# A decoder block on eight cores: normalisation tiles placed between attention tasks, and activations grouped by function

## The chip, the cores and the metric

The kernel runs on all 8 cores of one Trainium2 chip, each core with its own half of one sequence; the cores exchange nothing. A core has TensorE (PE, matrix products), ScalarE (ACT, activation functions by table), VectorE (DVE, elementwise work), GpSimd (POOL; here it issues the weight loads and does a few elementwise products) and SyncE (SP; it issues other loads and stores). Each engine runs its own instructions in program order and waits on semaphores for the others. The metric is device time in microseconds of the slowest core.

## What is computed

One layer of a block with two branches, for 4 sequences of 4096 rows and 1024 columns:

```python
h = _rmsnorm(x, norm_g[l])
proj = jnp.einsum('bsd,dn->bsn', h, w_in[l])
a_u, a_v, a_gate, b_qkv, b_gate, g_a, g_b = jnp.split(proj, split_pts, axis=-1)
# branch A: chunked causal gMLP; gelu and layernorm of v, then W_s v + b within 128-row chunks
ya = _gmlp_sgu(a_u, a_v, a_ws[l], a_bs[l], a_ln_g[l], a_ln_b[l]) * jax.nn.silu(a_gate)
ya = jnp.einsum('bsc,cd->bsd', ya, w_oa[l])
# branch B: windowed attention, (window, dilation) = (128, 1), (512, 4), (2048, 16); q and k are RMS-normalised
yb = _dilated_mixture(qkv, b_qn_g[l], b_kn_g[l]).reshape(bsz, seq, B_WIDTH)
yb = jnp.einsum('bsc,cd->bsd', yb * jax.nn.silu(b_gate), w_ob[l])
merged = jax.nn.sigmoid(g_a) * ya + jax.nn.sigmoid(g_b) * yb
x = x + jnp.einsum('bsd,de->bse', merged, w_out[l])
```

A core computes 2048 rows of output. For keys and values of the windows it also needs the 2048 rows before its own (the halo; zeros on the cores with the first half).

## The kernel before

The program records operations through a small helper: `c.op(engine, ...)` (L86) and `c.dma` (L102) look at the buffers that an operation reads and writes and set semaphore waits, one `Buf` a dependency. Engines therefore run in the order in which the Python code calls them. `Pipe.submit(s1, s2, lag)` (L183) calls a task's first half at once, then those second halves whose lag has passed, first in first out; `flush` calls the rest. Buffers come from `FreeList` pools; PSUM is 8 banks. `mm_group` (L283) is a chain of matrix products over 8 blocks of the 1024 columns, so nearly all products have line L285.

The stages:

1. *Prologue* (`p0_task`, L330 to L368): 32 row tiles of 128 rows, the core's own 16 (`xo`) and then the 16 of the halo (`xh`). For each, SP loads `xt` (six buffers), ScalarE squares and sums, and takes Ln and Exp to form the reciprocal root (L342 to L346), VectorE scales it into `hb` (L348), TensorE transposes 8 blocks (L358), VectorE copies them into `hTo` (own) or `hTh` (halo) (L360). `hTo` and `hTh` are one `Buf` each. Ahead of it VectorE and TensorE build `WT` and `cst` of the gMLP from the loads `aws` and `bsb` (L308 to L328). POOL issues weight loads into a ring of 8 (`wr`), three for each attention step.
2. *Attention* (L407 to L508): 4 head pairs, each with 3 steps (dilations 1, 4 and 16). A step is query tasks (4 of 512 columns), key tasks of the halo (1, 1 or 4) and of the own rows (4), value tasks (`v_s1`, 128-column products), and 8 window tasks of two blocks (`att`). A query or key task (`qk_task`, L380) is 8 products, a square on ScalarE (L387), one more product (L394), Ln and Exp (L396, L398) and a scaling on VectorE (L401). A window task is score products (L471), Exp (L475), masks on VectorE (L481), value products (L493) and a sum into `acc` (L502 on ScalarE in the first step, L504 on VectorE in the others).
3. *Gate of a head pair* (`fin`, L509 to L538): 4 times 8 products and tanh (L519) in the first half; in the second, sg (L524), Ln, Ln, Exp (L526 to L528) of the sums in `acc`, and three VectorE operations into `ybT`. With lag 1, tanh of a quarter and Ln/Exp of the quarter before alternate on ScalarE, and tanh and Ln/Exp lie in different activation tables.
4. *gMLP part A1* (`a1_task`, L552 to L595): 16 tiles. First half: 16 products with `Wv`, two Gelu (L561), two statistics (L563), their sum (L566), Ln and Exp (L567, L569), the normalised `vn` (L570). Second half, one task later: 8 products with `WT` (L580) and 8 VectorE operations into `sT` (L585).
5. *A2, C1 and the output* (from L597): the other products of both branches, the merge and the output projection.

## Time and profile before

| | us |
|---|---|
| median of 3 runs (lowest, highest) | 1278.38 (1208.54, 1315.12) |
| the profiled execution | 1207.13 |
| its span, slowest core (fastest core) | 1205.4 (1195.6) |
| busy in the span: TensorE, ScalarE, VectorE | 980.7 (81%), 627.9 (52%), 578.7 (48%) |
| activation table loads in the gates, L519 and L526 | 12 and 12 of 1.283 each |
| activation table loads in A1, L561 and L567 | 16 and 16 of 1.283 each |
| chain that ended last: TensorE, ScalarE, VectorE, DMA | 63%, 13%, 10%, 6% |

Times are those of the slowest core, core 7. A busy share is an average over stages whose limits differ. In the timeline a row is a stretch of like instructions: start, length, engine, line, operation, output<-input, count; in brackets stands the idle time before it and who ended it.

### The profile page before, as it was taken

What the parts mean: (1) busy time and instruction counts of PE and PEld (TensorE: products, weight loads), DVE (VectorE), ACT (ScalarE), POOL (GpSimd) and SP (SyncE); (2) the same over time, 40 slices, a digit from 0 to 9 for tenths busy, and PEclk for the clock granted to TensorE, in tenths of its full rate; (3) what the DMA queues carried; (4) which work ended last, traced back from release to release, by engine and by line L of the source; (5) the groups of instructions that cost most, each with busy time, mean ns of one, the idle gap of its engine ahead of it and who ended that gap; (6) DMA issues with size and microseconds to landing.
All of it is one profiled execution on the core that took longest, in us unless ns stands there. A gap on an engine that the chain in (4) does not pass through costs nothing.

```text
span 1205.4 us, 21241 instructions; the slowest of 8 cores (1195.6 to 1205.4 us)
## 1 busy us (share of the span) xinstructions
PE 980.7 (81%) x7264; PEld 554.8 (46%) x7264; DVE 578.7 (48%) x905; ACT 627.9 (52%) x1062; POOL 168.5 (14%) x162
## 2 busy tenths in 40 slices
PE   2359989689986899868898356458999899999998
PEld 1245657356473664736656122223444334444443
DVE  4693464644656456554565455555433112222233
ACT  3677775877758777587774754543333111111100
POOL 4000000000000000000001000003454334333200
PEclk9999999899897999989898687988999899999999
DMA  9962111122120220110005200001432865433077
GB/s 224 258 195 27 20 18 19 10 28 23 15 19 10 28 27 10 19 18 10 2 1 81 26 1 0 1 1 19 35 35 18 99 64 54 39 31 31 33 259 268
DMA packets 101624, 62.58 MB, mean 52 GB/s; under 512 B 88720, under 2 KB 92816, under 8 KB 101520
## 3 DMA queue, kind: packets, MB, share of 16 engines
q0 software_dynamic: 91728, 26.61, 22.6%
q1 hardware_dynamic: 7488, 26.23, 6.4%
q10 hardware_dynamic: 2304, 8.39, 2.2%
q8 instruction: 60, 0.98, 0.3%
q14 instruction: 44, 0.36, 0.1%
HBM read 79.44 MB, written 8.39 MB: 73 GB/s over the span
## 4 chain that ended last, share of the span: by engine, by line
PE 63%; ACT 13%; DVE 10%; issue 7%; DMA 6%; DVEq 0%; POOL 0%; ACTq 0%; SPq 0%; POOLq 0%
PE pb L285 56%; ACT E L475 4%; PE pb L493 3%; DVE sT L585 3%; DMA xt<-xo 3%; PE pb L394 2%; DVE sta L563 2%; DVE acc L504 2%; ACT L567 2%; PE pb L471 2%; DMA wr<-w_in 1%; DMA wout<-w_out 1%; ACT L526 1%; DVE E L481 1%; ACT vg L561 1%
## 5 line engine op out<-in xcount | busy, mean ns | idle before, releaser
L285 PE MATMUL pb<-hTo,wr 128*128 128x512 bf16 x1920 | 452.8, 389 | 9.8 <-DMA wr<-w_in 9.8
L285 PEld LDWEIGHTS pb<-hTo,wr 128*128 128x128 bf16 x1920 | 190.2, 100 | 239.9 <-issue 32.1
L109 POOL DMA_DIRECT2D wr<-w_in x72 | 63.9, 893 | 508.2 <-PE pb L394 330.1
L475 ACT ACTIVATE E<-pb 128x512 bf16<-128x512 f32 x192 | 111.9, 598 | 21.2 <-PE pb L471 9.8
L481 DVE TENSOR_TENSOR E<-E,cbf 128x512 bf16<-128x512 bf16 x192 | 81.6, 425 | 59.5 <-ACT E L475 49.5
L493 PE MATMUL pb<-E,Vaug 128*128 128x128 bf16 x768 | 69.3, 243 | 47.6 <-ACT E L475 27.2
L285 PE MATMUL pb<-wr,hTo 128*128 128x128 bf16 x1536 | 104.0, 221 | 0.0
L401 DVE SCALAR_TENSOR_TENSOR kT<-pb,cf,lr 128x512 bf16<-128x512 f32 (+1 forms) x72 | 71.7, 996 | 60.7 <-PE pb L394 37.7
L674 DVE SCALAR_TENSOR_TENSOR m<-ta,pb 128x512 f32<-128x512 f32 x32 | 22.0, 688 | 160.0 <-PE pb L285 160.0
L285 PEld LDWEIGHTS pb<-wr,hTo 128*128 128x128 bf16 x1536 | 96.4, 120 | 0.9
L387 ACT ACTIVATE sq<-pb 128x512 bf16<-128x512 f32 (+1 forms) x120 | 70.2, 585 | 33.8 <-PE pb L285 30.8
L667 ACT ACTIVATE ta<-pb 128x512 f32<-128x512 f32 x32 | 19.1, 597 | 127.8 <-PE pb L285 127.8
L493 PEld LDWEIGHTS pb<-E,Vaug 128*128 128x128 bf16 x768 | 54.3, 109 | 65.6 <-issue 60.1
L396 ACT ACTIVATE lr<-pb,cf 128x512 f32<-128x512 f32 (+1 forms) x120 | 80.9, 674 | 4.0 <-PE pb L394 3.8
L398 ACT ACTIVATE lr<-lr 128x512 f32<-128x512 f32 (+1 forms) x120 | 74.6, 622 | 11.0
L401 DVE SCALAR_TENSOR_TENSOR qT<-pb,cf,lr 128x512 bf16<-128x512 f32 x48 | 47.5, 990 | 57.4 <-PE pb L394 34.3
L580 PE MATMUL pb<-WT,vn 128*128 128x128 bf16 x128 | 12.2, 252 | 75.6 <-DVE vn L570 67.6
L622 POOL TENSOR_TENSOR gu<-gu,sT 128x512 f32<-128x512 f32 x32 | 40.5, 1264 | 224.5 <-DVE sT L585 168.6
L285 PE MATMUL pb<-Wv,hTo 128*128 128x512 bf16 x256 | 71.6, 444 | 0.0
L504 DVE TENSOR_TENSOR acc<-pb,acc 128x512 f32<-128x512 f32 x64 | 68.2, 1066 | 4.0 <-PE pb L493 2.7
L394 PE MATMUL pb<-sq,cbf 128*128 128x512 bf16 (+1 forms) x120 | 45.7, 381 | 29.5 <-ACT sq L387 29.5
L358 PE MATMUL pb<-cbf,hb 128*128 128x128 bf16 x256 | 32.4, 306 | 41.0 <-DVE hb L348 41.0
(72 smaller groups left out, 1184.6 us busy)
## 6 DMA issues: line engine op xcount, KB each, us to landing
wr<-w_in POOLq DMA_DIRECT2D x72, 256.0 KB, 5.2
xt<-xo SPq DMA_DIRECT2D x16, 512.0 KB, 12.5
xt<-xh SPq DMA_DIRECT2D x16, 512.0 KB, 7.0
xf<-xo ACTq DMA_DIRECT2D x16, 512.0 KB, 5.6
out<-ot SPq DMA_DIRECT2D x16, 512.0 KB, 5.2
Wv<-w_in POOLq DMA_DIRECT2D x2, 1024.0 KB, 8.6
wr<-w_oa POOLq DMA_DIRECT2D x8, 256.0 KB, 6.0
wout<-w_out POOLq DMA_DIRECT2D x2, 1024.0 KB, 14.1
```

Source lines behind the costliest of these rows:

```text
L109: eng.h.dma_start(out=out, in_=in_, **kw).then_inc(owner.dsem, 16)
L285: c.op(PE, lambda kc=kc: tn.matmul(ps, lhs_fn(kc), rhs_fn(kc), start=(kc == 0), stop=(kc == nk - 1)), reads=reads, writes=[pbuf], inc=(kc ...
L387: c.op(ACT, lambda: sc.activation(sq[:, 0:n], ps[:, 0:n], AF.Square), reads=[b_ps], writes=[b_sq])
L394: c.op(PE, lambda: tn.matmul(ps2[:, 0:n], bdones, sq[:, 0:n], start=True, stop=True), reads=[b_sq, b_cb], writes=[b_ps2])
L396: c.op(ACT, lambda: sc.activation(lr[:, 0:n], ps2[:, 0:n], AF.Ln, bias=eps64_c, scale=1.0), reads=[b_ps2, b_cf], writes=[b_lr])
L398: c.op(ACT, lambda: sc.activation(lr[:, 0:n], lr[:, 0:n], AF.Exp, scale=-0.5), reads=[b_lr], writes=[b_lr])
L401: c.op(DVE, lambda: ve.scalar_tensor_tensor(dst, pv_, gcol, rv_, ALU.mult, ALU.mult), reads=[b_ps, b_lr, b_cf], writes=[dstB])
L475: c.op(ACT, lambda: sc.activation(E[:, h].rearrange("p b c q -> p (b c q)"), sb[h][0][:], AF.Exp, scale=8.0), reads=[sb[h][1]], writes=[b_E])
L481: c.op(DVE, lambda: ve.tensor_tensor(ev, ev, mk.rearrange("p (h x) -> p h x", h=2), ALU.mult), reads=[b_E, b_cb], writes=[b_E])
L493: c.op(PE, lambda: tn.matmul(po[:, o_:o_ + 128], Vaug[:, blk, h, :], E[:, h, bi, pc, :], start=(pc == 0), stop=(pc == 1)), reads=[b_V, b_E ...
L504: c.op(DVE, lambda: ve.tensor_tensor(av, ov, av, ALU.add), reads=[b_po, b_acc], writes=[b_acc])
L622: c.op(POOL, lambda: gp.tensor_tensor(gu[:], gu[:], sT[:, j, tsl], ALU.mult), reads=[b_gu, b_sT], writes=[b_gu])
```

## The change

- The own tiles are no longer all done before attention. After each four of them comes one query task of the first step, which needs these four alone: `hTo` now has one `Buf` for 512 rows, `hTh` one for each 128 rows. The halo tiles run from the last to the first: one before the first key task, three among the remaining tasks of step one (one after each four), eleven among those of step two (one after each two), one after it. Prologue tasks have lag 2; `xt` has four buffers instead of six, `hb` four instead of three.
- The attention's buffers are laid out beside those of the prologue, since both now live at once. `WT` and `cst` are built after the attention, in front of A1, with loads of `aws` and `bsb` issued there.
- In a head pair's gate the four first halves come first, then the four second halves (`tg` has four buffers).
- In A1 the tiles go in groups of four: first halves of a group, then one Ln and one Exp for the four tiles of the group before, then the second halves of that group. `vg` has eight buffers. The normalised `vn` has moved into the second half.

The number and shapes of the other instructions stay as they were. The core of the diff:

```diff
-    hTo, b_hTo, off = ar.alloc("hTo", [128, 8, T], BF16, off)
+    hTo, _b_unused, off = ar.alloc("hTo", [128, 8, T], BF16, off)
+    b_hTo = [Buf(f"hTo{g}") for g in range(4)]
...
+    b_hTh = [Buf(f"hTh{i}") for i in range(NCH)]
...
-    xt_pool, off = mkpool("xt", 6, [128, D], F32, off)
+    xt_pool, off = mkpool("xt", 4, [128, D], F32, off)
...
-    hb_pool, off = mkpool("hb", 3, [128, D], BF16, off)
+    hb_pool, off = mkpool("hb", 4, [128, D], BF16, off)
...
-        pipe.submit(s1, s2, lag=1)
-
-    for ci in range(2 * NCH):
-        p0_task(ci)
-    pipe.flush()
...
+        return lambda: pipe.submit(s1, s2, lag=2)
...
+    own = [p0_task(ci, False) for ci in range(NCH)]
+    halo = {hc: p0_task(hc, True) for hc in range(NCH)}
+    t00 = step_tasks(0, 0)
+    for g in range(4):
+        for ci in range(4 * g, 4 * g + 4):
+            own[ci]()
+        pipe.flush()
+        t00[g]()
+    halo[15]()
+    pipe.flush()
+    pend_halo = [14, 13, 12]
+    for i, t in enumerate(t00[4:]):
+        t()
+        if i % 4 == 3 and pend_halo:
+            halo[pend_halo.pop(0)]()
...
+    pend_halo = list(range(11, -1, -1))
+    for i, t in enumerate(step_tasks(0, 1)):
+        t()
+        if i % 2 == 1 and pend_halo:
+            halo[pend_halo.pop(0)]()
...
+    def fin_tasks(hp):
...
+    def a1_ln(G):
+        st, b_st = A1S[G]["st"]
+        c.op(ACT, lambda: sc.activation(st[:, 48:52], st[:, ssl(57, 4, 2)], AF.Ln, bias=eps_c, scale=1.0),
+             reads=[b_st, b_cf], writes=[b_st])
+        c.op(ACT, lambda: sc.activation(st[:, 52:56], st[:, 48:52], AF.Exp, scale=-0.5), reads=[b_st], writes=[b_st])
...
+    for tc in range(4):
+        a1_s1(tc)
+    for G in range(1, 4):
+        for tc in range(4 * G, 4 * G + 4):
+            a1_s1(tc)
+        a1_ln(G - 1)
+        for tc in range(4 * (G - 1), 4 * G):
+            a1_s2(tc)
+    a1_ln(3)
+    for tc in range(12, 16):
+        a1_s2(tc)
```

How instructions stand now. First ScalarE at the second four of own tiles, in the changed program (L323, L325, L327: square, Ln and Exp of a tile; L360, L369, L371: square, Ln and Exp of a query task):

```order
L323 ACTIVATE junk_74,st_33_79<-xt_27_73 128x1024
L325 ACTIVATE st_33_79<-st_33_79,cf_44 128x1
L327 ACTIVATE st_33_79<-st_33_79 128x1
L360 ACTIVATE sq_16_60<-pb 128x512
L323 ACTIVATE junk_74,st_34_80<-xt_24_70 128x1024
L325 ACTIVATE st_34_80<-st_34_80,cf_44 128x1
L327 ACTIVATE st_34_80<-st_34_80 128x1
L369 ACTIVATE lr_19_63<-pb,cf_44 128x512
L371 ACTIVATE lr_19_63<-lr_19_63 128x512
L323 ACTIVATE junk_74,st_35_81<-xt_25_71 128x1024
```

Before, tiles followed each other here and the first L387 (the square of a query) stood behind the last tile of the halo; now a query's square stands between the last tile of one group and the first of the next, its Ln and Exp one tile later.

ScalarE at the end of the first head pair, before (L519 tanh; L526 to L528 Ln, Ln, Exp; L387 the next pair's first square):

```order
L519 ACTIVATE tg_46_945<-pb 128x512
L519 ACTIVATE tg_47_946<-pb 128x512
L526 ACTIVATE ty_50_949<-acc_941 64x512
L527 ACTIVATE ty_50_949<-acc_941 64x512
L528 ACTIVATE ty_50_949<-ty_50_949 128x512
L519 ACTIVATE tg_46_945<-pb 128x512
...
L528 ACTIVATE ty_50_949<-ty_50_949 128x512
L387 ACTIVATE sq_18_62<-pb 128x512
L526 ACTIVATE ty_51_950<-acc_941 64x512
L527 ACTIVATE ty_51_950<-acc_941 64x512
L528 ACTIVATE ty_51_950<-ty_51_950 128x512
L387 ACTIVATE sq_19_63<-pb 128x512
```

and the same place in the changed program (L499 tanh; L509 to L511; L360):

```order
L499 ACTIVATE tg_40_86<-pb 128x512
L499 ACTIVATE tg_41_87<-pb 128x512
L499 ACTIVATE tg_42_88<-pb 128x512
L499 ACTIVATE tg_43_89<-pb 128x512
L509 ACTIVATE ty_46_92<-acc_82 64x512
...
L509 ACTIVATE ty_47_93<-acc_82 64x512
L510 ACTIVATE ty_47_93<-acc_82 64x512
L511 ACTIVATE ty_47_93<-ty_47_93 128x512
L360 ACTIVATE sq_16_60<-pb 128x512
L360 ACTIVATE sq_17_61<-pb 128x512
```

The tanh now stand together, and the next pair's first square has moved from before the fourth Ln, Ln, Exp to behind it.

TensorE in A1, before (products with Wv, 16 a tile; products with WT, 8 a tile):

```order
L285 MATMUL pb<-Wv_9555,hTo_48 128x512 x32
L580 MATMUL pb<-WT_45,vn_56_9564 128x128 x8
L285 MATMUL pb<-Wv_9555,hTo_48 128x512 x16
L580 MATMUL pb<-WT_45,vn_57_9565 128x128 x8
L285 MATMUL pb<-Wv_9555,hTo_48 128x512 x16
```

and in the changed program, with the column sums of `WT` (L587) now just ahead:

```order
L587 MATMUL pb<-WT_9469,cbf_43 128x128 x4
L284 MATMUL pb<-Wv_9450,hTo_46 128x512 x128
L634 MATMUL pb<-WT_9469,vn_54_9461 128x128 x8
L634 MATMUL pb<-WT_9469,vn_55_9462 128x128 x8
L634 MATMUL pb<-WT_9469,vn_54_9461 128x128 x8
L634 MATMUL pb<-WT_9469,vn_55_9462 128x128 x8
L284 MATMUL pb<-Wv_9450,hTo_46 128x512 x64
```

Where one tile's Wv products and one tile's WT products alternated, 64 Wv products (128 at the start) now stand between sets of 32 WT products, and the WT products of the last eight tiles stand together at the end.

## Rows read from the trace of the kernel before

**Rows 1.** Stretches: PE, PEld, DVE, ACT, POOL busy, clock, DMA share, GB/s

```profile
0.00:88.80 88.80, 34.36 (x267) 25.97 (x268) 62.55 (x77) 52.56 (x129) 14.79 (x14) 1.00 0.93 230
96.80:163.40 66.60, 58.68 (x664) 40.70 (x663) 34.20 (x54) 51.81 (x93) 5.25 (x6) 0.95 0.25 25
```

**Rows 2.** Timeline of ScalarE, two neighbouring tiles in the prologue

```profile
34.21 1.06 ACT L342 ACTIVATE junk<-xt 128x1024 bf16<-128x1024 f32 x1
...
35.99 1.06 ACT L342 ACTIVATE junk<-xt 128x1024 bf16<-128x1024 f32 x1
```

**Rows 3.** Timeline of VectorE in the prologue, fourth own copy and last tile

```profile
26.26 0.68 DVE L360 COPY hTo<-pb 128x1024 bf16<-128x1024 bf16 x1
...
85.55 1.27 DVE L348 SCALAR_TENSOR_TENSOR hb<-xt,st,gbc 128x1024 bf16<-128x1024 f32 x1
...
88.15 0.69 DVE L360 COPY hTh<-pb 128x1024 bf16<-128x1024 bf16 x1 [0.73 <-PE pb L358]
```

**Rows 4.** Timeline of TensorE, first attention products and first halo keys

```profile
87.78 5.09 PE L285 MATMUL pb<-hTo,wr 128*128 128x512 bf16 x16
...
96.80 0.61 PE L285 MATMUL pb<-hTh,wr 128*128 128x128 bf16 x8
```

**Rows 5.** DMA issues by line: count, KB each, median us to landing

```profile
xt<-xo SPq DMA_DIRECT2D x16, 512.0 KB, 12.5
```

**Rows 6.** DMA issues from 9.1 to 9.6 us: the first weight

```profile
wr<-w_in POOLq DMA_DIRECT2D x1, 256.0 KB, 17.1
```

**Rows 7.** Timeline of ScalarE, two neighbouring key tasks of step one

```profile
103.62 0.60 ACT L387 ACTIVATE sq<-pb 128x512 bf16<-128x512 f32 x1
...
105.56 0.60 ACT L387 ACTIVATE sq<-pb 128x512 bf16<-128x512 f32 x1
```

**Rows 8.** Timeline of VectorE, window tasks of step two

```profile
158.05 0.96 DVE L481 TENSOR_TENSOR E<-E,cbf 128x512 bf16<-128x512 bf16 x2
...
159.92 0.94 DVE L481 TENSOR_TENSOR E<-E,cbf 128x512 bf16<-128x512 bf16 x2
```

**Rows 9.** Timeline of TensorE behind the first head pair's gate

```profile
236.32 0.59 PE L394 MATMUL pb<-sq,cbf 128*128 128x512 bf16 x1 [9.59 <-ACT sq L387]
```

**Rows 10.** Timeline of ScalarE at the same place

```profile
235.50 0.58 ACT L387 ACTIVATE sq<-pb 128x512 bf16<-128x512 f32 x1
...
238.08 0.58 ACT L387 ACTIVATE sq<-pb 128x512 bf16<-128x512 f32 x1
```

**Rows 11.** Timeline of VectorE, last quarter of the last head pair's gate

```profile
678.58 0.68 DVE L524 SCALAR_TENSOR_TENSOR sg<-tg,pb 128x512 f32<-128x512 f32 x1
...
680.75 0.69 DVE L533 SCALAR_TENSOR_TENSOR ybT<-ty,sg 128x512 bf16<-128x512 f32 x1
```

**Rows 12.** Timeline of VectorE in A1

```profile
712.65 0.81 DVE L570 TENSOR_SCALAR vn<-vg,sta 128x1024 bf16<-128x1024 f32 x1 [2.07 <-ACT sta L569]
713.38 3.53 DVE L585 SCALAR_TENSOR_TENSOR sT<-pb,cf,cst 128x128 f32<-128x128 f32 x8
...
721.44 0.81 DVE L570 TENSOR_SCALAR vn<-vg,sta 128x1024 bf16<-128x1024 f32 x1 [2.07 <-ACT sta L569]
```

**Rows 13.** Timeline of ScalarE in A1, the load of the Ln/Exp table

```profile
710.65 1.28 ACT L567 ACT_TABLE_LOAD   x1 [1.25 <-DVE sta L566]
```

**Rows 14.** Timeline of TensorE in A1, and the first products of A2

```profile
704.90 5.30 PE L285 MATMUL pb<-Wv,hTo 128*128 128x512 bf16 x16
...
714.05 3.62 PE L285 MATMUL pb<-Wv,hTo 128*128 128x512 bf16 x16
...
820.43 39.79 PE L285 MATMUL pb<-hTo,wr 128*128 128x512 bf16 x174
```

**Rows 15.** Timeline of all engines at the start: WT from its load

```profile
11.04 1.48 DVE L311 TENSOR_TENSOR wm<-aws,cbf 128x128 bf16<-128x128 f32 x4 [11.04 <-DMA aws<-aws]
...
13.47 0.42 DVE L317 COPY WT<-pb 128x512 bf16<-128x512 bf16 x1 [0.95 <-PE pb L316]
...
14.04 0.58 PE L321 MATMUL pb<-WT,cbf 128*128 128x128 bf16 x4 [0.68 <-DVE WT L317]
```

More of the change, by code:

```diff
@@ L403, in s2, with step_tasks @@
             banks.put(S["ps"]); banks.put((ps2, b_ps2)); sq_pool.put(S["sq"]); lr_pool.put((lr, b_lr))
-        pipe.submit(s1, s2, lag=1)
-    for hp in range(4):
-        for p, (win, d) in enumerate(PATTERNS):
+        return lambda: pipe.submit(s1, s2, lag=1)
+    def step_tasks(hp, p):
+        tasks = []
+        if True:
+            win, d = PATTERNS[p]
             nbo = NCH // d
@@ new lines, in fin_tasks @@
+        return tasks
+    own = [p0_task(ci, False) for ci in range(NCH)]
+    halo = {hc: p0_task(hc, True) for hc in range(NCH)}
+    t00 = step_tasks(0, 0)
+    for g in range(4):
+        for ci in range(4 * g, 4 * g + 4):
[9 more added lines that the diff above has]
+            halo[pend_halo.pop(0)]()
+    while pend_halo:
+        halo[pend_halo.pop(0)]()
@@ L539, in build_program @@
+    pend_halo = list(range(11, -1, -1))
+    for i, t in enumerate(step_tasks(0, 1)):
+        t()
+        if i % 2 == 1 and pend_halo:
+            halo[pend_halo.pop(0)]()
+    while pend_halo:
+        halo[pend_halo.pop(0)]()
+    for t in step_tasks(0, 2):
+        t()
+    for t in fin_tasks(0):
+        t()
+    for hp in range(1, 4):
+        for p in range(3):
+            for t in step_tasks(hp, p):
+                t()
+        for t in fin_tasks(hp):
+            t()
     pipe.flush()
@@ new lines, in build_program @@
+    tbk, b_tbk = banks.get()
+    tbv = tbk[:].bitcast(BF16).rearrange("p (k t) -> p k t", k=8)
+    for g in range(4):
+        c.op(PE, lambda: tn.transpose(tbv[:, g, :], wm_t[:, g, :], ident), reads=[b_wm, b_cb], writes=[b_tbk], inc=(g == 3))
+    c.op(DVE, lambda: ve.tensor_copy(WT[:], tbv[:, 0:4, :]), reads=[b_tbk], writes=[b_WT])
+    banks.put((tbk, b_tbk))
+    ps, b_ps = banks.get()
+    for g in range(4):
+        c.op(PE, lambda: tn.matmul(ps[:, g * 128:(g + 1) * 128], ones_m, WT[:, g, :], start=True, stop=True),
+             reads=[b_WT, b_cb], writes=[b_ps], inc=(g == 3))
@@ L593, in build_program @@
-    for tc in range(NCH):
-        a1_task(tc)
-    pipe.flush()
-    yaT, b_yaT, _ = ar.alloc("yaT", [128, 8, T], BF16, P_BASE)
     a2w = {}
```

261 lines of the change are left out of this document (134 added, 127 removed).

## The prediction, made before the changed kernel was run

> **What bounds the kernel now.** I first cut the 1205.4 us span of the profiled execution (1207.1 us with what lies around it) into stages with the view by stretches, then read each engine's timeline in the stages that the edits touch. Four stages matter.
>
> *Prologue, 0 to 88.8 us.* ScalarE is busy for 52.6 us, VectorE for 62.6, TensorE for 34.4, and the DMA engines are 93% busy [rows 1]. No attention product starts before the last halo tile: the first one stands at 87.78 [rows 4].
>
> *Attention steps one and two, to 163.4.* From the first halo key product at 96.80 [rows 4] to 163.4, where the third step's first product starts, are 66.6 us, with TensorE busy for 58.7 and ScalarE for 51.8 [rows 1]. In the query/key tasks, two ScalarE squares stand 1.94 us apart [rows 7], with no idle time noted between them and TensorE just as full: both engines set the pace. In the second step's window tasks VectorE sets it: mask to mask takes 1.87 us [rows 8].
>
> *End of each head pair.* The gate's tanh and the Ln/Exp need different tables, and TensorE stands idle for 9.59 us until the next pair's first square [rows 9, 10].
>
> *gMLP part A1, about 664 to 826.* VectorE repeats a chain: vn at 712.65, the next tile's at 721.44, 8.79 us later [rows 12]. Of this it waits 2.07 us for the reciprocal root, that is for the table load, Ln and Exp [rows 12, 13]. TensorE needs only 3.6 to 5.3 us of it for 16 wide products [rows 14].
>
> **Own tiles, one query task behind each four.** Order on ScalarE is now: square of the query task, tile 4, Ln and Exp of the query task, tiles 5, 6, 7. A tile takes ScalarE 1.78 us [rows 2]. With 0 at the fourth copy's end: the query's eight products come after TensorE idled, and then run at the 1.2 GHz level; the first 16 of attention took 5.09 us where 16 at the 2.4 GHz level take 3.62 [rows 4, 14], so the first eight took about 3.5 (the granted clock reads 1.00 over this stretch [rows 1], so the durations have to tell). Square to 4.3; tile 4 to 6.1; Ln and Exp (1.35) to 7.45; three tiles to 12.8; then VectorE's multiply, eight transposes and the copy, 3.3 (85.55 to 88.84 [rows 3]), to 16.2. Four tiles thus cost 16.2 us although the DMA queue could bring them faster: the chain across three engines is the bound, not the loads. A load is issued about 12.9 us before its tile is due (a buffer frees at the multiply, four tiles earlier), and xo loads took 12.5 us to land [rows 5], so they just fit. The first weight landed 17.1 us after its issue at 9.1, at 26.2 [rows 6]; with two xt loads and two constants fewer in front I take 24, which is also when the fourth copy ends (26.94 before [rows 3], less 3 us for constants that no longer come first). The last own copy ends at 24 + 3 x 16.2 = 72.6, and the first halo key product, after one more query, one halo tile and its copy, starts 9.4 us later, at 82.0. Before it stood at 96.80 [rows 4]: 14.8 us early, less 1.5 for products at the low level that now recur here: **-13.3**.
>
> **The 15 halo tiles that remain** are put between tasks of steps one and two, and each costs ScalarE 1.78, VectorE 1.27 + 0.69 [rows 3] and TensorE eight transposes (0.61 for eight products of that width, pipelined 0.5 [rows 4]). Nothing is saved on any of them; only idle time can hide them. Five fall in query/key tasks, where ScalarE has none: 5 x 1.78 = 8.9, of which about 2.5 moves under the V products that follow. Four fall under V products: 4 x 0.5 = 2.0. One falls in step one's window tasks, on ScalarE: 1.8. Four fall in step two's window tasks, on VectorE: 4 x 1.9 = 7.6, less 1.1 while that phase fills. The last costs about 1 in step three. Sum **+18**. From below: ScalarE had 66.6 - 51.8 = 14.8 us idle there, so 15 x 1.78 = 26.7 leaves at least 12. From above, all on the path: 28. Prologue together: **+5** (from -10, where ScalarE's idle time is used up, the four queries run at the high level, 4 x 1.75 less, and the first group ends 1.3 earlier; to +17, with all 28 on the path and the first weight at 26.2).
>
> **Gates grouped (tanh x4, then Ln, Ln, Exp x4).** Of six table loads per pair two remain; each is 1.28 us [rows 13], so ScalarE saves 5.1. But the next pair's first square, which stood before the fourth Ln/Exp trio (235.50; the trio lasts to 238.08, 1.98 us) [rows 10], now stands behind it: +2.0. The trios share two buffers that VectorE frees every 2.8 us [rows 11], and the last tanh waits for its products: +2.1 together. TensorE restarts only with that square, so each of three pairs gains **-1**, sum **-3** (between 0 and the whole 15).
>
> **A1 in groups of four.** The table load leaves the per-tile chain, 26 of its 32 loads go. But TensorE's order is now 4 tiles of Wv products, then the 4 spatial tiles of the group before, and the spatial products wait for vn from VectorE, which makes vn of a tile only after the eight sT of the tile before. So the two phases follow each other. Spatial phase per tile: vn 0.81, hand-over to TensorE and back 0.95 (the copy's wait in [rows 15]), eight sT 3.5 [rows 12]: 5.2. Between the last Wv product and the first vn: Gelu, table load, Ln, Exp, about 2.75. TensorE is free again 2.75 + 3 x 5.2 + 0.81 + 1.3 = 20.4 us after its Wv phase. A Wv phase is 4 x 3.45 = 13.8 [rows 14], plus about 1.75 after such a pause (16 took 5.30 instead of 3.62 [rows 14]). Whole: 15.5 + 13.8 + 2 x (20.4 + 15.5) + 20.4 + 20.8 = 142.4 us until TensorE begins A2. The start is late too: the mask product, transposes and column sums of WT now lie between the last gate and the first Wv product; they took from 11.04 to 14.62 = 3.6 us [rows 15]. Their loads hide under the last gates. The last gate ended on VectorE at 681.4 [rows 11]; it now ends between nothing and the 5.1 us earlier that ScalarE saves, and as VectorE still needs 2.8 for each quarter I take half, 2.4. So the first Wv product starts at 679.0 + 3.6 = 682.6, and A2 142.4 later at 825.0. Before, A2's first product stood at 820.43 [rows 14]: **+4.6** (-4 to +9: hand-over between 0.7 and 1.2, restart between none and 2.4). Against the chain that was: TensorE had the Wv products of two tiles done under the gates; that cover is gone.
>
> The pages on this. The Trainium skill, "ScalarE: Activation LUTs", section "Table sets: the hidden batching unit", asks to batch activations by table set, which is what both edits do; the trace agrees on the load, 1.28 us [rows 13], and the outcome by that rule is rival one. The Trainium skill, "TensorE: Matmul & The Clock Gate", section "Loop structure matters more than you think", speaks against it: bursts of products with waits between them run at the low clock. The trace agrees (5.30 against 3.62 us); without that the A1 sum would be three times 1.75 us less.
>
> **Sum.** 5 - 3 + 4.6 = +6.6 on 1207.1: about 1213 us. The median of the three runs before, 1278, is far above the profiled execution, and its fastest run (1208.5) agrees with it; my number is on the profiled scale.
>
> **Rivals.**
> 1. *Every removed table load counts in A1*: 26 x 1.28 = 33 us less there, with the other terms: 1207.1 + 5 - 3 - 33 = 1176. For it: the load stands in VectorE's repeated chain [rows 12, 13]. Against it: the serial phases above, which TensorE's order forces. 12%.
> 2. *Own loads become the wait* (slower). Only four xt buffers, and eight weights in the same DMA engines. It decides once a load takes more than 12.9 us. Before, 12.5 with six in flight [rows 5], the first weight 17.1 [rows 6]. At 19 us each of three groups grows by 6: +18, 1231, and with the A1 term at its upper end 1236. Against it: 93% busy DMA before moved more bytes at once than four tiles per 16 us do. 14%.
> 3. *Halo tiles cost only the bound from below or less*: ScalarE's idle time takes them and the query products run fast: 1207.1 - 10 - 3 + 4.6 = 1199. 17%.
>
> Forecast, 1200 to 1225 by itself: 57%.
>
> **The numbers.** A change under 2% (1183 to 1231) is about what cannot be told from none. Faster: rival 1 and a little of 3, 13%. Slower: most of rival 2, 11%. Within: 76%. The range 1190 to 1236 leaves out rival 1 and the far end of rival 2.
>
> **What would show it.** Right: the own copies' fourths about 16 us apart; the first halo key product near 82, step three's first product near 168 (163.4 + 5); four tanh in a row and a TensorE pause of 8 to 9 us at a pair's end; in A1 three TensorE stretches of some 20 us with eight narrow products every 5.2 us; first Wv product to A2 some 142 us. Wrong: step three well before 160 (halo hidden); ScalarE waiting for xt in the own tiles (rival 2); A1 under 120 us (rival 1).

## The result, and the profile after

The changed kernel takes 1228.24 us (median of 8 runs, 1227.58 to 1230.84); the kernel before takes 1207.21 (1206.93 to 1208.54). The ratio is 1.0175 (95% interval 1.0159 to 1.019): slower by 21 us, clearly beyond the interval, though under the 2% that the forecast does not tell from no change. The forecast was 1213, so 15 of the 21 us are to be explained. (Times here and below are medians of the runs in which no die got a lower clock than the other; with the others the median before was 1278.) The profiled execution took 1229.04 us, its span is 1228.0 on core 1. ScalarE's busy time fell from 627.9 to 566.5 us, most of it table loads, and the kernel still became slower.

First the own tiles, timeline of TensorE and of ScalarE (start, length, engine, line, operation, output<-input, count, idle before and who ended it):

```profile
23.65 3.57 PE L284 MATMUL pb<-hTo,wr 128*128 128x512 bf16 x8 [1.18 <-DVE hTo L341]
...
44.10 3.57 PE L284 MATMUL pb<-hTo,wr 128*128 128x512 bf16 x8 [1.18 <-DVE hTo L341]
...
60.40 3.57 PE L284 MATMUL pb<-hTo,wr 128*128 128x512 bf16 x8 [1.18 <-DVE hTo L341]
...
76.70 3.57 PE L284 MATMUL pb<-hTo,wr 128*128 128x512 bf16 x8 [1.18 <-DVE hTo L341]
```

```profile
31.64 1.06 ACT L323 ACTIVATE junk<-xt 128x1024 bf16<-128x1024 f32 x1 [3.72 <-DMA xt<-xo]
```

The four query tasks stand 20.45, 16.30 and 16.30 us apart, where the forecast had 16.2; the long one holds one wait of 3.72 us for an own tile's load. Each query's eight products take 3.57 us, the lower clock level (the granted clock reads 0.50 in the last three; over the first the record reads 1.00, though its products take as long). The first halo key product came at 86.18 (82.0 forecast; 96.80 in [rows 4]).

Then steps one and two. Busy time of PE, PEld, DVE, ACT and POOL in step two's query/key tasks, value tasks and window tasks, after (core 1):

```profile
118.92:143.13 24.21, 20.63 (x123) 9.86 (x121) 14.50 (x17) 21.02 (x41) 0.87 (x1) 1.00 0.32 76
143.13:156.51 13.38, 11.06 (x186) 10.47 (x185) 9.57 (x10) 8.30 (x19) 1.09 (x2) 1.00 0.46 101
156.51:180.28 23.77, 14.34 (x162) 10.82 (x161) 20.48 (x32) 19.14 (x41) 0.65 (x1) 0.67 0.35 79
```

and the same three stretches before (core 7):

```profile
124.35:142.51 18.16, 18.16 (x99) 8.75 (x97) 8.55 (x10) 16.14 (x28) 0.87 (x1) 1.00 0.15 15
142.51:151.76 9.25, 9.25 (x163) 9.05 (x162) 4.89 (x5) 4.32 (x8) 0.88 (x1) 1.00 0.32 33
151.76:163.41 11.65, 7.65 (x115) 5.70 (x113) 8.48 (x16) 9.42 (x17) 0.87 (x1) 0.85 0.24 24
```

Step two grew from 39.06 to 61.36 us. In the window tasks VectorE's work went from 8.48 to 20.48 us, and the granted clock (the column behind POOL) fell from 0.85 to 0.67: of the eight groups of eight value products in step two, seven take 1.01 us or a little more and one 0.61, where two took as long before and six 0.61.

The gates and A1, TensorE (answering [rows 9, 14]):

```profile
254.75 0.59 PE L367 MATMUL pb<-sq,cbf 128*128 128x512 bf16 x1 [9.04 <-DVE ybT L516]
...
700.31 0.59 PE L582 MATMUL pb<-cbf,wm 128*128 128x128 bf16 x4 [16.79 <-DVE wm L577]
...
701.96 30.34 PE L284 MATMUL pb<-Wv,hTo 128*128 128x512 bf16 x128
...
741.38 1.01 PE L634 MATMUL pb<-WT,vn 128*128 128x128 bf16 x8 [4.19 <-DVE vn L626]
746.65 1.01 PE L634 MATMUL pb<-WT,vn 128*128 128x128 bf16 x8 [4.26 <-DVE vn L626]
...
845.24 25.02 PE L284 MATMUL pb<-hTo,wr 128*128 128x512 bf16 x111
```

The pause at a pair's end is 9.04 us (9.59 before). A1 lasts 701.96 to 845.24, 143.3 us, with narrow products every 5.3 us that wait for `vn`.

Where the 22.6 us between the two spans lie, from the starts of these rows (core 7 before, core 1 after; the gate's own products start at 219.66 and 656.03 before, at 238.64 and 675.55 after; step three starts at 163.41 and 180.28):

| stretch | forecast | measured |
|---|---|---|
| to the first halo key product | -14.8 | -10.6 |
| query/key tasks of steps one, two (with products at the low level) | +7.9 | +7.6 |
| value tasks of steps one, two | +2.0 | +5.9 |
| window tasks of step one | +1.8 | +1.9 |
| window tasks of step two | +6.5 | +12.1 |
| step three to the first gate | +1 | +2.1 |
| first gate to last gate (three pairs) | -3 | +0.5 |
| last gate to A2 | +4.6 | +5.3 |
| A2 to the end | 0 | -2.2 |

The sum is 22.6. Cores differ: the distance from the first tanh of the first gate to that of the last is 435.5 to 441.3 us on the cores of after (median 440.7) and 440.3 to 444.1 before (median 441.4). So for the three pairs the two cores in the table give +0.5, the medians over eight cores -0.8.

### The profile page after: what moved, and what is told of

It reads as the page before. It is cut to its first block, busy times and chain, and to the rows that moved or that the text cites. A ratio compares the mean times of both kernels' runs of the same rounds, so it can differ in the third digit from the quotient of the medians.

```text
span 1228.0 us, 21105 instructions; the slowest of 8 cores (1211.8 to 1228.0 us)
## 1 busy us (share of the span) xinstructions
PE 983.9 (80%) x7264; PEld 555.2 (45%) x7264; DVE 581.2 (47%) x905; ACT 566.5 (46%) x996; POOL 168.4 (14%) x162
## 4 chain that ended last, share of the span: by engine, by line
PE 68%; DVE 11%; ACT 9%; issue 6%; DMA 5%; DVEq 0%; POOL 0%; ACTq 0%; SPq 0%; POOLq 0%
PE pb L284 60%; PE pb L470 3%; ACT E L452 3%; DVE sT L639 3%; DMA xt<-xo 2%; PE pb L367 2%; ACT junk L323 2%; DMA wout<-w_out 1%; PE pb L448 1%; DVE E L458 1%; DVE hb L329 1%; DMA wr<-w_in 1%; DVE acc L481 1%; DVE vn L626 1%; PE pb L634 1%
## 5 line engine op out<-in xcount | busy, mean ns | idle before, releaser
L284 PE MATMUL pb<-hTo,wr 128*128 128x512 bf16 x1920 | 460.4, 394 | 15.0 <-DMA wr<-w_in 10.3
L452 ACT ACTIVATE E<-pb 128x512 bf16<-128x512 f32 x192 | 112.0, 598 | 22.6 <-PE pb L448 10.4
L458 DVE TENSOR_TENSOR E<-E,cbf 128x512 bf16<-128x512 bf16 x192 | 81.6, 425 | 55.5 <-ACT E L452 44.8
L360 ACT ACTIVATE sq<-pb 128x512 bf16<-128x512 f32 (+1 forms) x120 | 69.5, 584 | 72.6 <-PE pb L284 67.0
L369 ACT ACTIVATE lr<-pb,cf 128x512 f32<-128x512 f32 (+1 forms) x120 | 80.9, 674 | 6.3 <-PE pb L367 6.0
L371 ACT ACTIVATE lr<-lr 128x512 f32<-128x512 f32 (+1 forms) x120 | 74.6, 621 | 11.6 <-ACT lr L369 0.7
L367 PE MATMUL pb<-sq,cbf 128*128 128x512 bf16 (+1 forms) x120 | 46.5, 388 | 31.7 <-DVE ybT L516 26.4
L339 PE MATMUL pb<-cbf,hb 128*128 128x128 bf16 x256 | 27.9, 276 | 54.3 <-DVE hb L329 54.1
L481 DVE TENSOR_TENSOR acc<-pb,acc 128x512 f32<-128x512 f32 x64 | 68.1, 1065 | 4.2 <-PE pb L470 3.3
L634 PE MATMUL pb<-WT,vn 128*128 128x128 bf16 x128 | 15.6, 298 | 66.9 <-DVE vn L626 66.9
L329 DVE SCALAR_TENSOR_TENSOR hb<-xt,st,gbc 128x1024 bf16<-128x1024 f32 x32 | 41.1, 1283 | 56.7 <-ACT st L327 56.7
```

Source lines behind the costliest of these rows:

```text
L284: c.op(PE, lambda kc=kc: tn.matmul(ps, lhs_fn(kc), rhs_fn(kc), start=(kc == 0), stop=(kc == nk - 1)), reads=reads, writes=[pbuf], inc=(kc ...
L329: c.op(DVE, lambda: ve.scalar_tensor_tensor(hb[:], xt[:], st[:, 2:3], gbc_t[:], ALU.mult, ALU.mult), reads=[b_xt, b_st, b_gbc], writes=[b_hb])
L360: c.op(ACT, lambda: sc.activation(sq[:, 0:n], ps[:, 0:n], AF.Square), reads=[b_ps], writes=[b_sq])
L367: c.op(PE, lambda: tn.matmul(ps2[:, 0:n], bdones, sq[:, 0:n], start=True, stop=True), reads=[b_sq, b_cb], writes=[b_ps2])
L369: c.op(ACT, lambda: sc.activation(lr[:, 0:n], ps2[:, 0:n], AF.Ln, bias=eps64_c, scale=1.0), reads=[b_ps2, b_cf], writes=[b_lr])
L371: c.op(ACT, lambda: sc.activation(lr[:, 0:n], lr[:, 0:n], AF.Exp, scale=-0.5), reads=[b_lr], writes=[b_lr])
```

## The experiments

All are edits to the changed kernel, each timed beside the kernel before on the same chip; "ratio" is to the kernel before. The chips differ from group to group (the kernel before took 1206.6 to 1209.2 us on them), so experiments are compared with each other by their ratios and by their traces. Stages are read from the starts of TensorE's products as in the table above; the stretch from the first halo key product to step three's first product holds the 15 later halo tiles and lasted 66.6 us before and 94.1 after. Three kernels below that differ from the changed one only behind step three took 94.8 to 94.9 for it, so under a microsecond there says nothing.

### The halo tiles off the pipe's count

```diff
-        return lambda: pipe.submit(s1, s2, lag=2)
+        if halo and ci < 15:
+            def beside():
+                s1()
+                while hpend:
+                    hpend.pop(0)()
+                hpend.append(s2)
+            return beside
...
```

> One edit to the changed kernel: the 15 later halo tiles stand at the same places among the tasks, but they no longer count as tasks of the pipe; the second half of a tile (transposes, copy) is called at the next halo tile. Theory, the count is what made them dear: each counted tile calls the second halves of its neighbours one task early, so TensorE, in order, stands before transposes whose hb VectorE has not made (1.08, 1.16, 0.88, 0.83, 1.26 and 3.24 us in step two of the changed kernel), and the two tiles behind the last window task pull the second halves of windows 7 and 8 ahead of step three (two masks and sums of VectorE, 2 x 1.87). Then 6 to 9 us come back, all before step three: from 1228 to 1219-1222, step three at 171-174 instead of 180.28. Rival, a halo tile costs its own ScalarE (1.78) and VectorE (1.97) time whatever the order: within 2 us of 1228, step three at 178 or later.

1231.13 us, ratio 1.0198 (1.0166 to 1.0231); the stretch lasted 96.3 us, step three started at 182.62. The theory fell (no time came back): the waits moved, they did not go.

```profile
181.38 1.01 PE L341 MATMUL pb<-cbf,hb 128*128 128x128 bf16 x8 [4.85 <-DVE hb L331]
182.62 3.19 PE L284 MATMUL pb<-hTo,wr 128*128 128x512 bf16 x7 [0.22 <-issue]
```

In this timeline of TensorE the products of step three stand behind transposes that wait 4.85 us for `hb`, which stands in VectorE's queue behind the masks and sums of the window tasks.

### The queries behind the own tiles, and six buffers

```diff
-    for g in range(4):
-        for ci in range(4 * g, 4 * g + 4):
-            own[ci]()
-        pipe.flush()
-        t00[g]()
+    for ci in range(NCH):
+        own[ci]()
     halo[15]()
     pipe.flush()
+    for g in range(4):
+        t00[g]()
```

> One edit to the changed kernel: all 16 own tiles run in a row, then halo tile 15, one emptying of the pipe, then the four query tasks that stood between them. Theory, the 16.3 us for four own tiles are the chain across three engines that the query and the emptying of the pipe make, not the loads: own tiles then follow each other as all tiles did before (28 copies in 61.9 us, 2.21 each), the last own copy stands near 50 and the first halo key product near 65 instead of 86.2: about 1207. If the four xt buffers set the pace (landing 8.4 to 12.5 us, then 1.78 and 1.28 on ScalarE and VectorE until the buffer is free: 11.5 to 15.5 for four tiles, 2.9 to 3.9 each), the key product stands at 73 to 85 and the time is 1215 to 1227. Rival, the queries were free between the tiles, and now cost their 4 x 1.94 us: 1228 or more.

1214.97 us, ratio 1.0071 (1.0045 to 1.0097): 13 us back, the case in which the four buffers set the pace. The first query product stood at 65.42, the first halo key product at 74.61, step three at 167.47 (12.8 earlier). Behind the first tile ScalarE stood 17.3 us in five waits for own tiles' loads (28.7 in six, of which 11.45 is the start), the longest behind the fourth tile:

```profile
31.33 1.06 ACT L323 ACTIVATE junk<-xt 128x1024 bf16<-128x1024 f32 x1 [11.49 <-DMA xt<-xo]
```

The next kernel adds two `xt` buffers for the own tiles, where `acc` lies later:

```diff
+    late = [ar.alloc(f"xt{i}", [128, D], F32, ACC_OFF + 4096 * (i - 4))[:2] for i in (4, 5)]
+    xt_pool.free += late
...
```

> One edit to the kernel with the queries behind the own tiles (1215): six xt buffers instead of four during the own tiles (the two more lie where the sums of attention come later). Theory, four buffers make the loads the wait (ScalarE stood 11.5 us for xt behind the fourth tile): with six, the tiles follow each other at 2.2 us as before, first query near 53 to 57 instead of 65.42, 1203 to 1207. Rival, the bytes of the first loads and weights set the pace, whatever the buffers: first query at 63 or later, 1213 or more.

1204.72 us, ratio 0.9957 (0.9935 to 0.9979): another 14 us by the ratios, and the first halo key product is 14.6 us earlier. The five waits sum to 4.9 us instead of 17.3 (15.7 with 10.80 at the start), though a load lands no sooner (median 9.8 us, 9.6 with four buffers): more are in flight. First query product, TensorE:

```profile
50.53 5.52 PE L284 MATMUL pb<-hTo,wr 128*128 128x512 bf16 x15 [0.22 <-issue]
```

So of the time up to the first halo key product (86.18), 26 us were the price of the queries between the own tiles and of the four buffers together (59.99 with both undone).

### All tiles ahead of the tasks

Own tiles, halo tiles, then the tasks, as before, with all else as in the changed kernel (`pend_halo` is empty in both steps):

```diff
+    for ci in range(NCH):
+        own[ci]()
+    for hc in range(15, -1, -1):
+        halo[hc]()
+    pipe.flush()
     for g in range(4):
-        for ci in range(4 * g, 4 * g + 4):
-            own[ci]()
-        pipe.flush()
         t00[g]()
...
```

> The changed kernel with the order of the prologue as it was before: 16 own tiles, 16 halo tiles, then the tasks; four xt buffers, grouped gates and grouped A1 stay. Theory, the order of the prologue costs +17 to +19 (step three at 180.3 instead of 163.4) and the gates and A1 together +2 to +5: 1209 to 1213, first halo key product near 97, step three near 164. If four xt buffers instead of six also pace the 32 tiles at 2.9 us or more, some 10 to 20 of this is lost again: 1219 to 1230. Rival, the loss lies behind the prologue (grouping of A1 and gates): 1225 or more although step three stands at 164.

1221.03 us, ratio 1.0106 (1.0081 to 1.013). The first query product stood at 97.14 instead of 87.78 [rows 4], step three at 173.55 instead of 163.41: in the old order the prologue is 9.4 us longer than it was. That is the four buffers: the same order with six, in the last kernel below, has its first query product at 83.52, 13.6 us earlier than here. From there on the stages last as before (66.9 us to step three). Against the kernel before (12.8 us by the ratio) this leaves some 3 us for all behind step three's start (1.6 forecast for gates and A1); against the changed kernel, step three is 6.7 us earlier.

### The halo tiles under the value tasks

```diff
+    with_halo(t00[4:], 5, [[14], [13, 12], [11], [10, 9], [8]])
+    with_halo(step_tasks(0, 1), 9, [[7, 6], [5], [4, 3], [2], [1, 0]])
...
```

`with_halo` calls a value task, the second halves of the tiles of the place before, and the first halves of the tiles of this place.

> One edit to the changed kernel: the 15 later halo tiles stand only between value tasks, 7 among the five of step one and 8 among the five of step two, and a tile's second half comes after the next value task; none stand among query, key or window tasks. Theory, a tile costs its time on the engine that sets the pace where it stands (ScalarE 1.78 among query and key tasks, VectorE 1.97 among window tasks); under the value tasks both are mostly idle, five tasks last 11.2 us on TensorE, and VectorE needs 7 x 1.97 + 1.7 = 15.5 and 8 x 1.97 + 1.7 = 17.5: the 15 tiles cost 10 to 13 us instead of 27.5, step three at 163 to 167 instead of 180.28, about 1212 instead of 1228. Rival, the hand-overs between engines that run in order cost the same wherever a tile stands: 1225 or more.

1235.31 us, ratio 1.021 (1.0185 to 1.0235): the rival, and worse. The stretch lasted 101.8 us. Query/key tasks went back to 18.2 in step two, but the value tasks rose from 7.9 and 9.2 (before) to 20.6 and 23.7. TensorE:

```profile
155.14 1.01 PE L339 MATMUL pb<-cbf,hb 128*128 128x128 bf16 x8 [3.26 <-DVE hb L329]
156.86 1.01 PE L339 MATMUL pb<-cbf,hb 128*128 128x128 bf16 x8 [0.71 <-DVE hb L329]
157.66 1.91 PE L284 MATMUL pb<-wr,hTo 128*128 128x128 bf16 x16
```

TensorE stands 3.26 us in front of a tile's transposes, and the next value products queue behind. Next the first half was called ahead of the value task of its place, so that two value tasks lie between it and the transposes:

```diff
-            t()
             k = i - v0
-            for s2 in due[:]:
-                s2()
+            old = due[:]
             due.clear()
...
                     s1()
                     due.append(s2)
+            t()
+            for s2 in old:
+                s2()
```

> One edit to the kernel with the 15 halo tiles under the value tasks (1236): a tile's first half is called ahead of the value task of its place instead of behind it, so that its squares do not stand behind that task's copy on ScalarE and its transposes come two value tasks, 4.4 us, later. Theory, hand-overs: under the value tasks TensorE stood 1.8 to 3.3 us before each slot's transposes, since the way square, Ln, Exp, multiply lasts over 3.3 us and a value task 2.2; with two tasks between, the slots fall to what VectorE needs (1.5 tiles x 1.97 + 0.35 = 3.3 us): 33 us for ten slots instead of 44, 1222 to 1227, or 1214 if the tail behind the last slot goes too. Rival, VectorE and ScalarE are full there and the hand-overs are only where it shows: 1232 or more.

1223.11 us, ratio 1.0142 (1.0118 to 1.0166), as the theory had it (1222 to 1227). The stretch is 91.2 us, 10.6 less than with the first half behind: hand-overs were that much (8 us by the ratios). It is still 24.6 over before. The two value stretches (busy as above):

```profile
94.80:112.17 17.37, 12.10 (x186) 10.96 (x185) 13.29 (x15) 14.95 (x36) 1.75 (x2) 0.95 0.63 144
142.94:160.50 17.56, 12.73 (x212) 11.84 (x210) 14.49 (x15) 15.13 (x36) 0.87 (x1) 1.00 0.56 136
```

ScalarE is now busy for 86% of them and VectorE for 77 and 83%. The value tasks are nearly full with 7 and 8 tiles, so little more can be hidden there.

### A tile's work on one engine shortened

In the 15 later halo tiles the multiply, the square, or both go over 128 of 1024 columns; the rest of that work is left out. A multiply fell from 1.28 to 0.35 us, a square from 1.04 to 0.29.

```diff
-            c.op(ACT, lambda: sc.activation(junk[:], xt[:], AF.Square, accum_out=st[:, 0:1]),
+            w = 128 if halo and ci < 15 else D
+            c.op(ACT, lambda: sc.activation(junk[:, 0:w], xt[:, 0:w], AF.Square, accum_out=st[:, 0:1]),
...
-            c.op(DVE, lambda: ve.scalar_tensor_tensor(hb[:], xt[:], st[:, 2:3], gbc_t[:], ALU.mult, ALU.mult),
+            c.op(DVE, lambda: ve.scalar_tensor_tensor(hb[:, 0:w], xt[:, 0:w], st[:, 2:3], gbc_t[:, 0:w], ALU.mult, ALU.mult),
```

> The changed kernel with the multiply of the 15 later halo tiles over 128 of 1024 columns (the rest of hb keeps old values): about 1 us of VectorE's 1.97 a tile is left out, ScalarE and TensorE keep theirs. Theory, VectorE is the price among step two's window tasks (five tiles there, 5 us) and in the hand-overs under the value tasks (three tiles, 2 to 3 us), not among query and key tasks, where ScalarE sets the pace: step three 6 to 9 us earlier than 180.28, the step's q/k part (118.92 to 143.13) within 1.5 us of its length, 1219 to 1222. Rival, ScalarE's time alone is the price everywhere: 1226 or more.

> The changed kernel with the square of the 15 later halo tiles over 128 of 1024 columns: about 0.9 us of ScalarE's 1.78 a tile is left out, VectorE and TensorE keep theirs. Theory, ScalarE is the price among query and key tasks (four in step two: 3.6 us off the part that takes 24.2) and in the window tasks of step one (1 to 2), and under the value tasks it is part of the hand-over (3 x 0.9); among step two's window tasks only the fill falls, by 0.9: step three 7 to 10 us earlier than 180.28, 1218 to 1222. Rival, VectorE's time alone is the price: 1226 or more.

> The changed kernel with both the multiply and the square of the 15 later halo tiles over 128 of 1024 columns (both parts left out together). The multiply alone took 2.7 us off the stretch from the first halo key product to step three (94.1 to 91.4), the square alone 6.3 (87.8). Theory, no engine alone is the price: a tile passes ScalarE, VectorE and TensorE one after the other, and where one is made shorter the next of them is the wait, so that both together take off more than the sum: 11 to 15, stretch 79 to 83, 1214 to 1219. Rival, the two are independent prices: 9, stretch 85, 1220. Other rival, what is left is TensorE's transposes and the low clock in the window tasks: under 8, stretch over 86.

Lengths of the stages in us, first halo key product to step three:

| | keys 1 | values 1 | windows 1 | query/key 2 | values 2 | windows 2 | sum | time |
|---|---|---|---|---|---|---|---|---|
| before | 8.7 | 7.9 | 10.9 | 18.2 | 9.2 | 11.7 | 66.6 | |
| changed | 10.3 | 9.6 | 12.8 | 24.2 | 13.4 | 23.8 | 94.1 | 1228.24 |
| short multiply | 11.7 | 9.5 | 12.8 | 23.9 | 12.1 | 21.4 | 91.4 | 1225.61 |
| short square | 10.3 | 8.9 | 12.1 | 22.1 | 11.9 | 22.5 | 87.8 | 1224.21 |
| both short | 10.7 | 8.8 | 11.9 | 21.9 | 10.8 | 19.7 | 83.8 | 1217.72 |
| ahead of values | 11.0 | 17.4 | 12.6 | 18.2 | 17.6 | 14.5 | 91.2 | 1223.11 |

The ratios are 1.0149 (multiply, 1.0128 to 1.0171), 1.014 (square, 1.0123 to 1.0157) and 1.0094 (both, 1.007 to 1.0119). Both gains in the stretch were under what was expected (2.7 for 6 to 9, 6.3 for 7 to 10), but where they fall fits: the multiply counts in the windows (2.4) and values (1.3) of step two, not in its query/key tasks (0.3), and the square counts there (2.1). Both together took off 10.3, a little over the sum of 9.0: the stretch of 83.8 lies between the theory (79 to 83) and independent prices (85), and as it varies by 0.8 us from kernel to kernel, this does not decide between them. In step two's windows three multiplies lie between the first mask and step three's first product (last section); shortened, they leave out 2.8 us of VectorE's work, and this part became 2.1 shorter (20.14 to 18.06), so VectorE sets the pace through most of it. What holds the other 17.2 us of the 27.5 (the rest of the two engines' work, eight transposes a tile, the low clock level in the windows) was not separated.

### A1 and the gates

A1 in the old order, Ln, Exp and `vn` tile by tile (`a1_ln` now makes `vn` too):

```diff
+    for tc in range(16):
+        a1_s1(tc)
+        a1_ln(tc // 4, tc % 4)
+        if tc:
+            a1_s2(tc - 1)
+    a1_s2(15)
...
```

> The changed kernel with A1 in the old order: Ln, Exp and vn of a tile right behind its statistics, its spatial products one tile later; everything else as in the changed kernel. Theory, grouping trades 26 table loads for two phases that follow each other and costs about 5 us net: 1223, A1 from first Wv product to A2 some 138 us instead of 143.3, with 32 more table loads seen on ScalarE. Rival, every table load removed counts (26 x 1.28): 1261.

1228.76 us, ratio 1.0177 (1.0159 to 1.0195); A1 lasted 141.0 us (702.37 to 843.41) with its table loads back, 2.3 less than grouped. Removing 26 loads bought nothing, and the 5 us that the theory expected back were not there either: the time is that of the changed kernel. The next kernel keeps the grouping and lets the phases overlap:

```diff
     for G in range(1, 4):
-        for tc in range(4 * G, 4 * G + 4):
-            a1_s1(tc)
+        a1_wv(4 * G)
+        a1_stat(4 * G)
         a1_ln(G - 1)
-        for tc in range(4 * (G - 1), 4 * G):
-            a1_s2(tc)
+        a1_vn(4 * G - 4)
+        a1_sp(4 * G - 4)
+        for k in range(1, 4):
+            a1_wv(4 * G + k)
+            a1_vn(4 * G - 4 + k)
+            a1_sp(4 * G - 4 + k)
+            a1_stat(4 * G + k)
...
```

(`a1_wv`: wide products and Gelu; `a1_stat`: statistics; `a1_vn`, `a1_sp`: the second half. The first tile of a group has its statistics and the group's Ln and Exp ahead of `a1_vn`.)

> The changed kernel with A1 still grouped by table, but the wide products of a tile of one group alternate with the spatial tile of the group before (vn, narrow products, eight sT), instead of four and then four; a tile's statistics come behind the sT, and the two halves of vg have a dependency each. Theory, grouped A1 is long (143.3 us) because its two phases follow each other, TensorE idle in the one and VectorE in the other: VectorE needs 2 x 0.69 + 0.21 + 0.81 + 3.53 = 5.93 us a tile, so 12 alternated tiles take 71 to 76, with 14 ahead, some 21 behind and three table changes of 3: about 112 to 118, 25 to 31 us less: 1197 to 1203. Rival, A1 is bound by VectorE's work as it is and the order does not matter: 1225 or more.

1202.69 us, ratio 0.9944 (0.9925 to 0.9964): 28 us back by the ratios; A1 lasted 116.9 us (703.41 to 820.30), 26.4 less. VectorE in it:

```profile
772.91 0.76 DVE L638 TENSOR_SCALAR vn<-vgB,sta 128x1024 bf16<-128x1024 f32 x1
774.30 3.53 DVE L655 SCALAR_TENSOR_TENSOR sT<-pb,cf,cst 128x128 f32<-128x128 f32 x8 [0.64 <-PE pb L650]
777.75 1.48 DVE L623 BATCH_NORM_STATS2 sta<-vgA 128x6 f32<-128x512 f32 x2
```

VectorE now goes from `sT` to the statistics without idling, and only 0.64 us of hand-over is left in a tile. It sets the pace of the alternated tiles, which [rows 12] did not show: there it waited for the table. (Over the whole of A1, with the group changes, it is busy for 79.0 of 116.9 us.) Whether the overlap would give as much without the grouping, no run here shows.

The gates in the old order, a quarter's second half one task behind its first:

```diff
-            tasks.append(lambda s1=s1: pipe.submit(s1))
...
-            tasks.append(lambda s2=s2: pipe.submit(s2))
+            tasks.append(lambda s1=S1[g], s2=s2: pipe.submit(s1, s2, lag=1))
```

> The changed kernel with the gates in the old order: the second half of a quarter one task behind its first half, so tanh and Ln alternate on ScalarE and each quarter loads two tables again. Theory, grouping gave about 0.5 to 1 us at each of three pairs and 2.3 at the last: 1230 to 1234. Rival, each of the four removed loads of a pair counts: 16 x 1.28 = 20 more, 1248. Other rival, grouping costs something that the trace hides, since the next pair's first square now waits behind all Ln and Exp: 1226 or less.

1232.98 us, ratio 1.0199 (1.0178 to 1.022): by the ratios grouping the gates is worth 2.9 us, though their intervals overlap (5.4 forecast). In the traces it is about 3: over eight cores the median from the first tanh of the first gate to that of the last is 441.8 us here and 440.7 grouped, and from there to the first Wv product 25.4 and 23.1. At the last gate TensorE's pause is 18.63 us here, 16.79 grouped.

```profile
705.30 0.58 PE L583 MATMUL pb<-cbf,wm 128*128 128x128 bf16 x4 [18.63 <-DVE wm L578]
```

### Put together

Queries behind the own tiles with six buffers, and A1 overlapped; then the same with the halo tiles ahead of the value tasks, or all halo tiles ahead of the tasks.

> The two edits that paid, in one kernel: queries behind the own tiles with six xt buffers (1204.7), and A1 with its two phases overlapped (1202.9); gates grouped, halo tiles interleaved as in the changed kernel. Theory, they lie in stages that follow each other, so the gains add: 1228.5 - 24 - 26 = 1179, about 2.4% under the kernel before. Rival, one gain is taken back later (the clock, or loads that come due sooner): 1190 or more.

1174.27 us, ratio 0.9731 (0.9716 to 0.9745). The gains add: 2.18% and 2.31% off the changed kernel's 1.0175 give 0.9726.

> The combined kernel (1174.3) with the 15 halo tiles ahead of the value tasks, as in the kernel that took 91.2 us from the first halo key product to step three where the changed kernel took 94.1. Theory, the place of the tiles matters little, each costs 1.6 to 1.8 us anywhere: 1.7 less at step three, 1171 to 1174. Rival, with the queries behind the own tiles the value tasks come sooner and the halo loads are late there: 1177 or more.

1170.58 us, ratio 0.9694 (0.9673 to 0.9716): the fastest version, 3.1% under the kernel before, though its interval touches that of the one above. The stretch of the halo tiles lasted 89.0 us.

> The combined kernel (1174.3) with all 16 halo tiles ahead of the queries, behind the own tiles, none among the tasks; six xt buffers for all 32 tiles. Theory, a halo tile costs 2.1 to 2.4 us in a row (four buffers: 31.7 for 15) and 1.75 among the tasks (92.9 - 66.6 = 26.3 for 15), so interleaving them is worth 5 to 10 us: 1180 to 1184, steps one and two back at 66.6. Rival, in a row they are as cheap as among the tasks: within 2 us of 1174.

1179.68 us, ratio 0.9772 (0.9754 to 0.9789). The first query product comes at 83.52 and the stretch is 66.9 again: interleaving the 15 halo tiles is worth 5 us, or 9 with the tiles ahead of the value tasks.

```profile
83.52 5.66 PE L284 MATMUL pb<-hTo,wr 128*128 128x512 bf16 x16
```

## Why the prediction was right and wrong

*Own tiles: right in mechanism, 4 us short.* The chain through three engines gives 16.3 us for four tiles. "A load is issued about 12.9 us before its tile is due [...] so they just fit" failed once, 3.72 us: rival 2 in one group of three. The query task, by keeping the engines, hid the rest: with the queries gone and four buffers, ScalarE waited 11.49 us for that same tile and 5.8 us in four more waits. The forecast saw that this chain bounds the tiles, and did not ask what the same tiles cost without it.

*The halo tiles: the mis-sized term, +18 forecast (+19.2 with the products at the low level), 29.6 measured: 27.5 up to step three and 2.1 in it.* The query/key and step one's window parts came as worked out (7.6 for 7.9, 1.9 for 1.8), and ScalarE never waited for a halo tile's load. The steps that failed are two. "Four fall under V products: 4 x 0.5 = 2.0" took TensorE's time alone as the price. They cost 5.9: five tiles' transposes came to stand there (2.4 us), and TensorE stood 0.22 to 1.26 us in front of four of them (2.8 us), since a tile's way from ScalarE's square to the end of VectorE's multiply (148.21 to 151.41, 3.2 us, for the tile with the longest wait) outlasts the value products that TensorE still has in front of the transposes, and all engines run in order. Making the way shorter or calling it earlier gave time back. "Four fall in step two's window tasks, on VectorE: 4 x 1.9 = 7.6, less 1.1 while that phase fills" cost 12.1. TensorE after, with the end of the same tasks before underneath:

```profile
160.37 0.61 PE L339 MATMUL pb<-cbf,hb 128*128 128x128 bf16 x8 [3.24 <-DVE hb L329]
...
179.47 1.01 PE L470 MATMUL pb<-E,Vaug 128*128 128x128 bf16 x8 [1.20 <-DVE E L458]
180.28 2.34 PE L284 MATMUL pb<-hTo,wr 128*128 128x512 bf16 x5
```

```profile
163.41 1.89 PE L285 MATMUL pb<-hTo,wr 128*128 128x512 bf16 x8
165.13 0.61 PE L493 MATMUL pb<-E,Vaug 128*128 128x128 bf16 x8
...
167.31 0.61 PE L493 MATMUL pb<-E,Vaug 128*128 128x128 bf16 x8
```

and VectorE after, at the first and the last mask (L458), and the first mask before (L481):

```profile
158.94 1.28 DVE L329 SCALAR_TENSOR_TENSOR hb<-xt,st,gbc 128x1024 bf16<-128x1024 f32 x1 [1.56 <-ACT st L327]
160.14 0.94 DVE L458 TENSOR_TENSOR E<-E,cbf 128x512 bf16<-128x512 bf16 x2
...
178.90 0.43 DVE L458 TENSOR_TENSOR E<-E,cbf 128x512 bf16<-128x512 bf16 x1 [0.46 <-DVE E L458]
179.25 0.68 DVE L341 COPY hTh<-pb 128x1024 bf16<-128x1024 bf16 x1
179.84 1.28 DVE L329 SCALAR_TENSOR_TENSOR hb<-xt,st,gbc 128x1024 bf16<-128x1024 f32 x1
```

```profile
153.86 0.95 DVE L481 TENSOR_TENSOR E<-E,cbf 128x512 bf16<-128x512 bf16 x2 [2.95 <-ACT E L475]
```

The fill is a loss instead of a saving: the transposes wait 3.24 us for a multiply that itself waits for ScalarE, and the first mask comes 3.6 us behind the first score product instead of 2.1, +1.5. From the first mask to step three's first product are 20.14 us, with VectorE busy for 18.59 of them, where there were 9.55, with 8.48 busy. The tiles are only part of these 10.1 us of work: three multiplies and four copies lie there and the start of one more multiply, some 6.4 us. The other 3.7 are two window tasks' masks and sums (2 x 1.87), which the forecast put at nothing. Before, step three's first product stood ahead of the last two groups of value products (165.13, 167.31); now it stands behind all eight, since the two tiles called behind the last window task count as tasks of the pipe and call those second halves first. This size is counted from the timeline. Taking the tiles off the count did not free it, as step three then waited 4.85 us for a tile's multiply in VectorE's queue behind the same masks and sums. The bound from below ("ScalarE's idle time takes them", rival 3) was far off: no order tried brought the 15 tiles under 22 us.

*Gates: the right way, but smaller.* -3 and -2.4 were forecast; undoing the grouping gives about 3 in all, some 2 of it at the last gate. What is left between the gates, about 1 us by the medians, is smaller than the difference between cores.

*A1: right.* 142.4 us forecast, 143.3 measured; the first Wv product at 701.96 is 3.3 us behind the last gate's end on VectorE (698.66; 3.6 forecast). Rival 1 (26 loads count) is out: tile by tile, with the loads, A1 took 141.0. The Trainium skill, "ScalarE: Activation LUTs", section "Table sets: the hidden batching unit", asks to batch activations by set. This case agrees only when the phases overlap as well: 141.0 tile by tile, 143.3 grouped, 116.9 grouped and overlapped. That section counts about 2.7 us for a table load; the rows here show 1.28, which is what the prediction rightly used.

*What speaks for the whole change:* the Trainium skill, "Perfetto Trace Analysis", section "Optimization Strategy", says that stages with different busiest engines may gain from being interleaved. For the halo tiles this held, by 5 to 9 us for 15 tiles (six buffers, against the same tiles in a row); for the queries between own tiles it did not, since one query task that the pipe is emptied for makes the chain of three engines visible four times.

## What to carry to other kernels

Work moved between tasks of engines that run in order need not vanish into their idle time: 15 tiles cost 22 to 35 us wherever they were put, though ScalarE's idle time would have left 12. Price such work on each engine that it passes, call its stages so early that no queue stands in front of a half-done one, and look which other tasks it pulls ahead when it counts as one of them. When grouping removes a cost (table loads), look whether it puts two phases one behind the other, and overlap them again. Before interleaving a stage, ask what it would cost by itself with enough buffers.
